# Six early out-projection parts dealt over five token tiles of the retention: 2, 1, 1, 1, 0 and one behind, instead of 1, 1, 1, 0, 0 and three behind

## The chip, the core and the metric

The kernel runs on one core of a Trainium2 chip. The time is the device time of one execution in microseconds (us). TensorE is called PE (its matmuls) and PEld (its weight loads), VectorE DVE, ScalarE ACT, GpSimd POOL and SyncE SP. Each engine takes its instructions strictly in the order of its own program; engines meet at semaphores only.

## What is computed

One inference step of a two-layer trunk over 128 context tokens and 512 latent tokens, model width 1024. The part of the reference that matters here:

```python
h = rms_norm(x, lw['norm1_g']) * (1 + sc1) + sh1
u, vg, ca, cg, rq, rk, rv, rgf, rgb, cq, ckv_raw, kpe = jnp.split(h @ lw['w_in'], splits, axis=-1)
y_a = chunk_spatial_gating(...)
y_b = conformer_conv(...)
y_c, s_f, s_b = bidirectional_retention(rq, rk, rv, rgf, rgb, ...)
y_d, ckv, kpe = latent_attention(...)
x = x + g1 * (jnp.concatenate([y_a, y_b, y_c, y_d], axis=-1) @ lw['w_out'])
h2 = rms_norm(x, lw['norm2_g']) * (1 + sc2) + sh2
x = x + g2 * expert_choice_ffn(h2, ...)
```

The out-projection contracts 1024 mixed columns, a quarter of which (`y_c`) come from the retention. In `bidirectional_retention` each token of each head and direction gets inner (masked scores times values) plus cross (decayed queries times the state before the chunk), then a normalisation over the 64 columns of the head, a gate, and the sum of both directions.

## The kernel before, in words

Tokens are handled in five tiles of 128: tiles 0 to 3 are the latent tokens, tile 4 (`CTX`) the context. After all input projections, the attention and the convolution comes the step `retention`, and after it the step `out`. The order of every engine is written out by hand.

In `retention` PE first makes the state products (L974). Then, for each tile t in the order 0, 1, 2, 3, CTX:

- `ret_scores(t+1)` (L983): the scores of the next tile, into the two `narrow` banks. These banks have to be emptied by DVE first.
- `ret_cross(t)` (L1001): queries times states, into the two `turned` banks. They have to be emptied by ACT first; tile 0 also waits for the states, which DVE computes (L1887). Tile CTX has no cross products.
- `ret_inner(t)` (L1011): masked scores times values, which waits until DVE has masked the scores of this tile (`masked_scores`, L1873).

ACT copies the two halves of the result to `otok` (L1315). DVE then takes a tile through `centre` (L1898 and L1899), `variance` (L1903, on squares that ACT made at L1550) and `ret_finish` (L1909, L1910, L1913 and L1915). DVE's own order in the loop over t is: mask tile t+1, centre tile t, variance of tile t-1, finish tile t-2. Behind the loop stand the variance of the last tile and the finish of the last two. When all five tiles are finished (semaphore `s_yc`), PE turns the result (`turn_rows`, L721), ACT copies it into `yT` (L1315 and L1377), and the remaining out-projection `out_proj` starts.

Six of the eight chunks of the out-projection's contraction (`OTHERS`) don't need the retention. A call `out_part(l, t, u, OTHERS)` multiplies these six for one tile t and one unit u of 256 output columns: six products 128x256 (L1047), called a part below. Every product here is in float32 and shows as two records in the trace, so that a part is x12 there. Six parts are made inside `retention`: units 0 to 2 of tile CTX and units 0 to 2 of tile 0. Their weights (three units of `w_out`) and their `wide` banks are the same wherever they stand. `out_proj` adds the two chunks of the retention to these parts and does the rest.

Of the kernel before, what the change touches and what calls it, by code (L numbers as in the profile page):

```python
# [30 lines left out]
CTX = TS  # L31
# [31 lines left out]
NSTREAM = 3  # L63
# [254 lines left out]
def build(nc, io):  # L318
    ctx = ExitStack()
    with ctx:  # L320
# [3 lines left out]
        def sem(name):  # L324
            return ctx.enter_context(nc.semaphore(name))
# [22 lines left out]
        def par(name, *dims, parts=(0, P)):  # L348
            return carve(par_r, PAT[name][0], *(dims or (PARAMS[name],)), parts=parts)
# [133 lines left out]
        W = Jobs(W_JOBS, 0, 0, sem("wide_done"), [sem("wide_out0"), sem("wide_out1")])  # L483
# [41 lines left out]
        def bank(R, job, rows=P):  # L525

            return {id(W): psW, id(T): psT, id(N): psN}[id(R)][0:rows, R.buf(job), :]
# [18 lines left out]
        def settle(eng):  # L546


            eng.sem_inc(s_passed, 1)
# [127 lines left out]
        def _(pe):  # L677
# [3 lines left out]
            def next_unit(l):  # L681
                n = unit_no[0]
                unit_no[0] += 1
                per_layer, earlier = units_before(n)

                pe.wait_ge(s_unit[n % NSTREAM], (l * per_layer + earlier + 1) * 16)
                return stream[:, n % NSTREAM, :, :]
# [243 lines left out]
            def turn_rows(l, name, rows):  # L931

                for c in range(NG):
                    o = bank(T, f"{name}.{c}")
                    transposes(l, f"{name}.{c}", [(o[:, t * P:(t + 1) * P], rows[:, t, c * P:(c + 1) * P]) for t in range(TS)])
                o = bank(T, f"{name}.p")
                transposes(l, f"{name}.p", [(o[:, c * P:(c + 1) * P], rows[:, CTX, c * P:(c + 1) * P]) for c in range(NG)])
# [22 lines left out]
            def retention(l):  # L960

                pe.wait_ge(s_kdk, 2 * l + 2)
                W.taken(pe, l, "rv.s")
                W.taken(pe, l, "rv.p")
                for t in range(NT):
                    N.claim(pe, l, f"kv.{t}")
                    o = bank(N, f"kv.{t}")
                    dirs = [d for d in range(2) if t == CTX or (t < TS - 1 if d == 0 else t > 0)]
                    for d in dirs:
                        for c in range(NG):  # L970
                            for half in range(2):
                                h = 2 * c + half
                                at = (d * NG + c) * 64
                                ins = mm(o[half * 64:half * 64 + 64, at:at + 64], kdk[:, d, t, h * 64:(h + 1) * 64], rv[:, t, h * 64:(h + 1) * 64], start=True, stop=True)  # L974
                    N.finish(ins)

                def ret_scores(t):
                    for half in range(2):
                        N.claim(pe, l, f"rs.{t}.{half}")
                    for c in range(NG):  # L980
                        for half in range(2):
                            p = slice(half * 64, half * 64 + 64)
                            ins = mm(bank(N, f"rs.{t}.{half}")[:, c * P:(c + 1) * P], kT[p, c, t * P:(t + 1) * P], qT[p, c, t * P:(t + 1) * P], start=True, stop=True)  # L983
                            if c == NG - 1:
                                N.finish(ins)

                def ret_cross(t):
                    if t == 0:
                        pe.wait_ge(s_qtd, 2 * l + 2)
                        pe.wait_ge(s_sret, l + 1)  # L990
                    for half in range(2):
                        T.claim(pe, l, f"ro.{t}.{half}")
                    if t == CTX:
                        return
                    for d in range(2):
                        for c in range(NG):
                            for half in range(2):
                                p = slice(half * 64, half * 64 + 64)
                                first = t == (0 if d == 0 else TS - 1)
                                st = par("s0", 2, NG, NOPE)[p, d, c, :] if first else sret[p, t, d, c, :]  # L1000
                                mm(bank(T, f"ro.{t}.{half}")[:, (d * NG + c) * 64:(d * NG + c + 1) * 64], qTd[p, d, c, t * P:(t + 1) * P], st,  # L1001
                                   start=(d == 0 and c == 0), stop=False)

                def ret_inner(t):
                    for half in range(2):
                        N.taken(pe, l, f"rs.{t}.{half}")
                    for half in range(2):
                        for d in range(2):
                            for c in range(NG):
                                h = 2 * c + half  # L1010
                                ins = mm(bank(T, f"ro.{t}.{half}")[:, (d * NG + c) * 64:(d * NG + c + 1) * 64], sm[:, t % 2, d, half * GW + c * P:half * GW + (c + 1) * P],  # L1011
                                         rv[:, t, h * 64:(h + 1) * 64], start=(t == CTX and d == 0 and c == 0), stop=(d == 1 and c == NG - 1))
                        T.finish(ins)


                ret_scores(0)
                for j in ("pw.0", "pw.1"):
                    W.taken(pe, l, j)
                for j in (LAST_VALUES - 1, LAST_VALUES):
                    N.taken(pe, l, f"pv.{j}")  # L1020
                pe.wait_ge(s_mixed, 2 * l + 2)
                settle(pe)
                out_weights[:] = [next_unit(l) for _ in range(NSTREAM)] + [out3]
                for t in range(NT):
                    if t < NSTREAM:
                        if t == 0:
                            W.claim(pe, l, f"o.{CTX}")
                        out_part(l, CTX, t, OTHERS)
                    if t + 1 < NT:
                        ret_scores(t + 1)  # L1030
                    ret_cross(t)
                    ret_inner(t)
                W.claim(pe, l, "o.0")
                for u in range(NSTREAM):
                    out_part(l, 0, u, OTHERS)
                pe.wait_ge(s_yc, (l + 1) * NT)
                turn_rows(l, "yc", yct)

            RET_CHUNKS = (2 * NG, 2 * NG + 1)
            OTHERS = tuple(k for k in range(KD) if k not in RET_CHUNKS)  # L1040
            ALL = OTHERS + RET_CHUNKS
            out_weights = []

            def out_part(l, t, u, chunks):

                for k in chunks:
                    ins = mm(bank(W, f"o.{t}")[:, u * GW:(u + 1) * GW], yT[:, k, t * P:(t + 1) * P], out_weights[u][:, k, :],  # L1047
                             start=(u % 2 == 0 and k == OTHERS[0]), stop=(u % 2 == 1 and k == RET_CHUNKS[-1]))
                return ins
# [27 lines left out]
            def out_proj(l):  # L1077
# [3 lines left out]
                for i, t in enumerate(OUT_TILES):  # L1081
                    chunks = RET_CHUNKS if i < 2 else ALL
                    if i >= 2:
# [226 lines left out]
        def _(act):  # L1310
# [110 lines left out]
            def scales_out(l, j):  # L1421

                dst, _, scales_ = value_parts(j)
                N.wait(act, l, f"pv.{j}")
                A(dst, scales_, ACT.Identity).then_inc(s_scales_out, 1)
# [13 lines left out]
            for l in range(DEPTH):  # L1439
                for s in STEPS:  # L1440
                    kind, _, arg = s.partition(":")
                    if kind == "mod" and int(arg.split("-")[0]) >= MOD_FIRST:
                        modulation(l, *map(int, arg.split("-")))
# [225 lines left out]
        def _(dve):  # L1669
# [395 lines left out]
            for l in range(DEPTH):  # L2065
                l_[0] = l
                chain.start_layer(l)
                for s in STEPS:
                    kind, _, arg = s.partition(":")
                    if s == f"mod:0-{MOD_FIRST}":  # L2070
                        for which, u in mod_order(0, MOD_FIRST):
# [249 lines left out]
```

## Time and profile before

| what | us |
|---|---|
| median of 3 runs (2109.42 to 2115.57) | 2111.23 |
| time of the profiled execution | 2113.24 |
| span of its instructions | 2111.4 |
| PE busy | 1960.2 (93% of the span) |
| DVE busy | 525.9 (25%) |
| ACT busy | 471.9 (22%) |
| mean granted PE clock | 0.965 of full |

The mean shares say little about the change: it touches a stretch of some 40 us in each of the two layers, 366 to 407 us and 1404 to 1445 us after the span's start. Times below are counted from that start. "Granted clock" is the share of PE's full clock: 1.00 is 2.4 GHz and 0.50 is 1.2 GHz; a value between is a stretch that holds both.

### The profile page before, as it was taken

Reading aid. Unit: us, or ns where it says so; the run is one execution under the profiler, and the core shown is the slowest. Engines: PE = TensorE matmul, PEld = TensorE weight load, DVE = VectorE, ACT = ScalarE, POOL = GpSimd, SP = SyncE. Lnnn points to the kernel's source line nnn. Section 1 sums busy time; section 2 is a strip of 40 time slices with the busy share of each in tenths; the row PEclk is TensorE's granted clock in tenths of the full one; section 3 lists DMA queues with packets and bytes.
Section 4 is the critical chain, followed back from the end, with each engine's and each line's share of the span. In section 5 each row is a group of like instructions: output and inputs, shape, how many; then the busy total and the mean of one; then the engine's idle time right before and its main releaser. Section 6 shows DMA issues by size and latency. Waiting matters only on the chain.

```text
span 2111.4 us, 36634 instructions
## 1 busy us (share of the span) xinstructions
PE 1960.2 (93%) x15008; PEld 1099.3 (52%) x15008; DVE 525.9 (25%) x1193; ACT 471.9 (22%) x1031; POOL 150.5 (7%) x124
## 2 busy tenths in 40 slices
PE   5999999994999999999979999989879999999995
PEld 3756677882434444343456656778634443434342
DVE  1257122624111110111121841245421111111112
ACT  2232233222212111111131223332321111212112
POOL 0000001000010110101000000000001101011110
PEclk9999899996999999999989999999889999999998
DMA  9213123147899999999943122225449999999997
GB/s 307 84 58 120 41 81 103 68 175 285 327 390 393 385 394 389 390 393 390 388 143 119 64 80 80 68 76 207 171 179 384 392 391 390 392 390 394 386 397 250
DMA packets 210040, 533.78 MB, mean 253 GB/s; under 512 B 17072, under 2 KB 99376, under 8 KB 209712
## 3 DMA queue, kind: packets, MB, share of 16 engines
q1 hardware_dynamic: 191824, 493.52, 61.5%
q0 software_dynamic: 12288, 23.07, 5.1%
q10 hardware_dynamic: 5856, 16.16, 1.9%
q8 instruction: 53, 0.87, 0.2%
q14 instruction: 19, 0.16, 0.0%
HBM read 506.59 MB, written 26.12 MB: 252 GB/s over the span
## 4 chain that ended last, share of the span: by engine, by line
PE 68%; DMA 14%; SPq 8%; DVE 4%; issue 3%; ACT 2%; ACTq 0%; DVEq 0%; POOLq 0%
PE wide L1169 13%; DMA ring<-w_up 12%; PE wide L765 9%; PE wide L755 8%; PE wide L1177 7%; SPq L595 7%; PE wide L1047 7%; PE narrow L1200 6%; PE wide L1213 3%; PE turned L721 2%; PE wide L882 1%; PE narrow L701 1%; PE narrow L1070 1%; PE narrow L918 1%; PE wide L1188 1%
## 5 line engine op out<-in xcount | busy, mean ns | idle before, releaser
L1169 PE MATMUL wide<-ring,ht 128*64 128x512 f32 x2048 | 454.9, 599 | 9.5 <-DMA ring<-w_up 4.9
L1169 PEld LDWEIGHTS wide<-ring,ht 128*64 128x64 f32 x2048 | 143.7, 138 | 305.2 <-issue 278.5
L1177 PE MATMUL wide<-ring,ht 128*32 128x256 f32 x4096 | 234.3, 380 | 0.0
L1200 PE MATMUL narrow<-ring,ht 128*64 128x512 f32 x1024 | 233.8, 598 | 0.0
L2034 DVE TENSOR_TENSOR ht<-ht,wide 128x512 f32<-128x512 f32 x64 | 35.5, 554 | 680.4 <-ACT ht L1625 460.0
L765 PE MATMUL wide<-stream,ht 128*128 128x256 f32 (+1 forms) x960 | 192.4, 362 | 3.5 <-DVE ht L1704 3.5
L1177 PEld LDWEIGHTS wide<-ring,ht 128*32 128x32 f32 x4096 | 126.5, 110 | 108.2 <-issue 31.3
L765 PEld LDWEIGHTS wide<-stream,ht 128*128 128x128 f32 x960 | 169.4, 190 | 24.2 <-issue 4.0
L755 PE MATMUL wide<-ht,stream 128*128 128x128 f32 (+1 forms) x640 | 178.4, 441 | 0.0
L1625 ACT ACTIVATE ht<-wide 128x512 f32<-128x512 f32 x32 | 19.1, 597 | 623.4 <-PE wide L1169 623.4
L2200 POOL DMA_INDIRECT moe_sums<-ht x64 | 99.5, 1554 | 773.9 <-DVE ht L2051 695.5
L755 PEld LDWEIGHTS wide<-ht,stream 128*128 128x128 f32 x640 | 99.1, 198 | 72.6 <-issue 72.6
L1200 PEld LDWEIGHTS narrow<-ring,ht 128*64 128x64 f32 x1024 | 67.8, 136 | 118.4 <-issue 115.8
L1213 PE MATMUL wide<-ring,ht 128*32 128x256 f32 x2048 | 117.1, 381 | 0.0
L1047 PE MATMUL wide<-stream,xn_yt 128*128 128x256 f32 x480 | 112.9, 391 | 1.6 <-ACT xn_yt L1377 1.6
L1315 ACT ACTIVATE ring<-wide 128x640 f32<-128x640 f32 (+7 forms) x56 | 40.2, 721 | 286.9 <-PE wide L765 156.2
L1047 PEld LDWEIGHTS wide<-stream,xn_yt 128*128 128x128 f32 x480 | 92.3, 196 | 14.6 <-ACT xn_yt L1315 2.0
L1779 DVE SCALAR_TENSOR_TENSOR ring<-ring,param_cols 128x670 f32<-128x670 f32 x120 | 99.4, 916 | 0.0
L1213 PEld LDWEIGHTS wide<-ring,ht 128*32 128x32 f32 x2048 | 63.3, 110 | 64.4 <-issue 26.0
L1617 ACT ACTIVATE ht<-turned,mod_cols,scale 128x64 f32<-128x64 f32 (+1 forms) x256 | 74.2, 394 | 9.1 <-PE turned L1160 8.7
L2051 DVE SCALAR_TENSOR_TENSOR ht<-narrow,ht 128x512 f32<-128x512 f32 x32 | 24.0, 750 | 183.7 <-PE narrow L1200 183.7
L2042 DVE TENSOR_SCALAR ht<-turned,scale,mod_cols 128x64 f32<-128x64 f32 (+1 forms) x256 | 60.9, 311 | 18.8 <-PE turned L1160 18.8
(263 smaller groups left out, 1576.8 us busy)
## 6 DMA issues: line engine op xcount, KB each, us to landing
ring<-w_gate SPq DMA_DIRECT2D x256, 512.0 KB, 12.5
ring<-w_up SPq DMA_DIRECT2D x256, 512.0 KB, 14.1
ring<-w_down SPq DMA_DIRECT2D x128, 1024.0 KB, 19.7
stream<-w_mod SPq DMA_DIRECT2D x38, 1024.0 KB, 5.5
stream<-w_in SPq DMA_DIRECT2D x20, 1024.0 KB, 7.4
ring<-w_mod SPq DMA_DIRECT2D x10, 1024.0 KB, 12.0
stream<-w_out SPq DMA_DIRECT2D x6, 1024.0 KB, 5.9
moe_sums<-x ACTq DMA_DIRECT2D x10, 512.0 KB, 6.8
```

The source lines that it names most:

```text
L595: sp.dma_start(ring[:, k, i, :], src.rearrange("l e p n -> (l e p) n")).then_inc(s_slot[k], 16)
L755: ins = mm(o[:, lo:hi], w[:, k, c * P:(c + 1) * P], hT[:, k, lo:hi], start=(k == 0), stop=(k == KD - 1))
L765: ins = mm(o[:, n * width:(n + 1) * width], src[:, k, t * P:(t + 1) * P], w[:, k, 0:width], start=(k == 0), stop=(k == KD - 1))
L1047: ins = mm(bank(W, f"o.{t}")[:, u * GW:(u + 1) * GW], yT[:, k, t * P:(t + 1) * P], out_weights[u][:, k, :], start=(u % 2 == 0 and k == OTH ...
L1169: ins = mm(psW[h * 64:(h + 1) * 64, 0, w * HALFW:(w + 1) * HALFW], xT[:, k, 0:CAPS], ring[:, k, w, h * HALFW:(h + 1) * HALFW], start=(k == ...
L1177: ins = mm(psW[q * STRIP:(q + 1) * STRIP, 1, w * QW:(w + 1) * QW], xT[:, k, CAPS:SLOTS], ring[:, k, w, q * QW:(q + 1) * QW], start=(k == 0 ...
L1200: ins = mm(psN[c * 64:(c + 1) * 64, 0, :], hmT[:, j, h_ * 64:(h_ + 1) * 64], ring[:, KD + k // 2, k % 2, c * HALFW:(c + 1) * HALFW], start ...
L1213: ins = mm(psW[q * STRIP:(q + 1) * STRIP, 1, HALFW:HALFW + QW], hmpT[:, j, q_ * STRIP:(q_ + 1) * STRIP], ring[:, KD + k // 2, k % 2, q * Q ...
L1617: ins = A(xT[:, k, lo:lo + n], bank(T, job)[:, k * GROWS + lo:k * GROWS + lo + n], ACT.Identity, scale=A2[:, k, s_:s_ + 1], bias=modT[:, 3 ...
L1779: ins = V.scalar_tensor_tensor(cacc[:, c, :], src, w[:, c, k:k + 1], cacc[:, c, :], ALU.mult, ALU.add)
L2042: ins = V.tensor_scalar(xT[:, 4 + k, lo:lo + n], bank(T, job)[:, k * GROWS + lo:k * GROWS + lo + n], A2[:, 4 + k, s_:s_ + 1], modT[:, 3 * ...
L2200: Q.indirect_dma_start(dst, bass.IndirectOffsetOnAxis(tables[:, j, e:e + 1], 0), src, None, compute_op=ALU.add).then_inc(s_added, 16)
```

## The change

A table `FILL` says which parts stand in front of which tile's other work: two in front of tile 0, one in front of tiles 1, 2 and 3, none in front of CTX. One part of tile 0 stays behind the last tile. Before, one part stood in front of tiles 0, 1 and 2, and three behind the last tile. No instruction is added or taken away.

```diff
                 for t in range(NT):
-                    if t < NSTREAM:
-                        if t == 0:
-                            W.claim(pe, l, f"o.{CTX}")
-                        out_part(l, CTX, t, OTHERS)
+                    if t == 0:
+                        W.claim(pe, l, f"o.{CTX}")
+                    if t == 2:
+                        W.claim(pe, l, "o.0")
+                    for tile, u in FILL[t]:
+                        out_part(l, tile, u, OTHERS)
                     if t + 1 < NT:
                         ret_scores(t + 1)
                     ret_cross(t)
                     ret_inner(t)
-                W.claim(pe, l, "o.0")
-                for u in range(NSTREAM):
-                    out_part(l, 0, u, OTHERS)
+                out_part(l, 0, 2, OTHERS)
                 pe.wait_ge(s_yc, (l + 1) * NT)
                 turn_rows(l, "yc", yct)

+            FILL = (((CTX, 0), (CTX, 1)), ((CTX, 2),), ((0, 0),), ((0, 1),), ())
```

The order of PE at the head of the loop over tiles, before. `narrow<-ring` are scores (tile 0, then tile 1), `turned<-` the cross and inner products of tile 0, `wide<-stream,xn_yt` the parts.

```order
L983 MATMUL narrow<-ring 128x128 x4
L1047 MATMUL wide<-stream,xn_yt 128x256 x6
L983 MATMUL narrow<-ring 128x128 x4
L1001 MATMUL turned<-param_cols,ht 128x64 x4
L1001 MATMUL turned<-ht 128x64 x4
L1011 MATMUL turned<-ring 128x64 x8
```

The same place after the change, where the line of a part has become L1048.

```order
L983 MATMUL narrow<-ring 128x128 x4
L1048 MATMUL wide<-stream,xn_yt 128x256 x12
L983 MATMUL narrow<-ring 128x128 x4
L1001 MATMUL turned<-param_cols,ht 128x64 x4
L1001 MATMUL turned<-ht 128x64 x4
L1011 MATMUL turned<-ring 128x64 x8
```

The scores of tile 1, and all that stands behind them, now have two parts ahead of them instead of one.

The order of PE at the end of the loop, before: the inner products of tile 2, the scores of CTX, the cross products of tile 3, the inner products of tiles 3 and CTX in one row (x16), three parts in one row (x18), and the turning of the result (L721).

```order
L1011 MATMUL turned<-ring 128x64 x8
L983 MATMUL narrow<-ring 128x128 x4
L1001 MATMUL turned<-ht 128x64 x4
L1001 MATMUL turned<-param_cols,ht 128x64 x4
L1011 MATMUL turned<-ring 128x64 x16
L1047 MATMUL wide<-stream,xn_yt 128x256 x18
L721 MATMUL turned<-const_cols,ring 128x128 x10
```

The same place after the change.

```order
L1011 MATMUL turned<-ring 128x64 x8
L1048 MATMUL wide<-stream,xn_yt 128x256 x6
L983 MATMUL narrow<-ring 128x128 x4
L1001 MATMUL turned<-ht 128x64 x4
L1001 MATMUL turned<-param_cols,ht 128x64 x4
L1011 MATMUL turned<-ring 128x64 x16
L1048 MATMUL wide<-stream,xn_yt 128x256 x6
L721 MATMUL turned<-const_cols,ring 128x128 x10
```

One part moved in front of the scores of CTX and the products of tile 3; one part, not three, stands between the last inner products and the turning.

## Rows read from the trace of the kernel before

**Rows 1.** Chain that ended last, layer 0: start us, us, engine, output, line

```profile
366.13 2.83 PE wide L1047 x12
368.96 0.65 PE narrow L983 x8
369.60 0.69 issue
...
371.40 1.93 PE turned L1011 x16
373.33 2.65 PE wide L1047 x12
...
376.62 0.84 PE turned L1001 x16
...
389.99 1.42 DVE ring L1873 x4
391.55 3.34 PE turned L1011 x16
394.89 9.78 PE wide L1047 x36
...
407.19 8.01 PE wide L1047 x36
```

**Rows 2.** Timeline, layer 0's retention: start, us, engine, line, operation, [idle before <-releaser]

```profile
385.49 0.38 ACT L1315 ACTIVATE ring<-turned 128x256 f32<-128x256 f32 x1 [0.51 <-PE turned L1011]
385.97 0.69 DVE L1898 TENSOR_REDUCE stats<-ring 128x8 f32<-128x512 f32 x1 [1.77 <-ACT ring L1315]
...
389.09 0.38 ACT L1315 ACTIVATE ring<-turned 128x256 f32<-128x256 f32 x1 [0.50 <-PE turned L1011]
...
391.32 0.68 DVE L1898 TENSOR_REDUCE stats<-ring 128x8 f32<-128x512 f32 x1
...
403.88 0.42 DVE L1915 TENSOR_TENSOR ring<-ring 128x256 f32<-128x256 f32 x1
```

**Rows 3.** Busy time by stretch, layer 0: stretch, us, engines (instructions), PEclk, DMA share, GB/s

```profile
388.90:391.50 2.60, 0.15 (x2) 0.01 (x1) 2.57 (x8) 0.38 (x1) 0.00 (x0) 1.00 0.00 0
391.50:394.90 3.40, 3.35 (x17) 3.38 (x18) 3.30 (x7) 1.17 (x3) 0.00 (x0) 0.56 0.00 0
394.90:399.00 4.10, 4.10 (x11) 3.27 (x12) 3.96 (x9) 1.28 (x3) 0.00 (x0) 0.54 0.71 231
399.00:404.70 5.70, 5.70 (x29) 4.93 (x28) 5.43 (x16) 0.30 (x1) 0.00 (x0) 1.00 0.07 22
404.70:408.00 3.30, 2.06 (x14) 1.57 (x13) 0.21 (x2) 1.89 (x4) 0.00 (x0) 1.00 0.00 0
...
421.00:440.00 19.00, 19.00 (x105) 17.12 (x105) 4.81 (x11) 3.61 (x9) 0.00 (x0) 1.00 1.01 411
```

**Rows 4.** Timeline, layer 1's retention

```profile
1432.28 10.01 PE L1047 MATMUL wide<-stream,xn_yt 128*128 128x256 f32 x36
...
1441.47 0.42 DVE L1915 TENSOR_TENSOR ring<-ring 128x256 f32<-128x256 f32 x1
```

**Rows 5.** Chain that ended last: like work on PE with and without a wait before

```profile
471.97 0.56 PE turned L721 x4
...
479.06 1.03 PE turned L721 x4
...
517.29 16.07 PE wide L1169 x64
...
552.96 13.88 PE wide L1169 x64
...
1547.33 16.46 PE wide L1169 x64
```

**Rows 6.** Timeline, layer 0, PE ahead of the experts

```profile
513.72 1.30 PE L1160 MATMUL turned<-const_cols,xn_yt 80*128 80x80 f32 x8 [8.00 <-issue]
```

**Rows 7.** Waits of SP's queue, 468 to 520 us: who waited for whom

```profile
SPq L549 <- PE narrow L701: 7.9, 1, 7.9
```

## The prediction

> **What bounds the kernel now.** The change moves PE work within one stretch of each layer, so the means of the page are of no help; I read that stretch, first by the chain of work that ended last, then by the timeline, then by its busy time and clock in short pieces. From the first part on, the chain runs on PE for tiles 0 to 2 [rows 1]. It then leaves PE: DVE centres tile 2 at 385.97 and comes, after other work, to masking the scores of CTX (389.99 to 391.41), for which PE stands still before the last inner products at 391.55. From there the chain is on PE again: inner products 3.34 us, three parts 9.78 us, up to 404.67.
>
> That last piece of the chain is almost a tie, and this decides the case. DVE ends its last row at 403.88 + 0.42 = 404.30 [rows 2], 0.37 us before PE is through with its three parts. In layer 1 it is 1441.89 for DVE and 1442.29 for PE, 0.40 apart [rows 4]. And DVE is not idle on the way: in the four stretches from 388.9 to 404.7 us it is busy 2.57 of 2.60, 3.30 of 3.40, 3.96 of 4.10 and 5.43 of 5.70 us [rows 3]. The turning of the result needs both engines, so PE's three parts are slow work that lies wholly beside DVE's.
>
> Why they are slow shows in the same rows: after PE's wait the granted clock is 0.56 and 0.54, that is 1.2 GHz for most of the time, and 1.00 later. Three parts at the 2.65 us that one takes in the loop [rows 1] are 7.95 us, not 9.78; and the inner products of CTX take 3.34 us where a tile's take 1.93. The wait and the low clock together make PE 2.6 + 1.41 + 1.83 = 5.8 us later, and DVE's work hides nearly all of it.
>
> **What the change costs and gives, one layer.** The work on each engine stays the same.
>
> *Two parts ahead of tile 0.* Before, one part runs from 366.13 for 2.83 us, then the scores of tile 1 (0.65), then 0.69 us of waiting for the states, and the inner products of tile 0 start at 371.40 [rows 1]. With a second part of 2.65 us the scores of tile 1 end at 366.13 + 2.83 + 2.65 + 0.65 = 372.26, the states are there, cross products of 0.84 us follow as for tile 1, and inner products start at 373.10: **1.70 us later**. The wait for the states hides the other 0.95.
>
> *Tiles 1 and 2* keep one part each, so PE keeps its pace and the 1.70 us. DVE waits for these tiles, not PE for DVE: before it centres tile 2 it is idle 1.77 us for ACT's copy, which had waited for PE [rows 2]. So centring tile 2 is 1.70 us later too.
>
> *A part ahead of tile 3.* Now the inner products of tile 3 end 1.70 + 2.65 = 4.35 us later. Before, ACT's copy of them ends at 389.09 + 0.38 = 389.47; DVE, which starts 0.10 us behind such a copy (385.49 + 0.38 to 385.97), could have centred tile 3 at 389.57, but was busy until 391.32 [rows 2]. After, the copy ends at 393.82 and DVE can start at 393.92. DVE itself is ready at 391.32 + 1.70 = 393.02, so it now waits 0.9 us for PE where it waited for nothing. Centring tile 3 is 393.92 - 391.32 = **2.60 us later**.
>
> *The end of DVE.* From 391.32 to 404.30 DVE has 13 us of its own work without a gap worth mentioning, and nothing in it got shorter. It ends at 406.90. PE follows a DVE result after 0.14 us (391.41 to 391.55), so the turning starts at 407.04 instead of 404.67: **+2.37 us**; in layer 1, with 1441.89 + 2.60 + 0.14 against 1442.29, +2.34.
>
> *What goes on PE.* DVE masks the scores of CTX 1.70 us later, from 391.69 to 393.11, which is before ACT has emptied the banks of tile 3 (393.82). The inner products of CTX need both, so they start at about 393.9, right behind those of tile 3 (ACT's last copy starts when these end, 389.09 + 4.35 = 393.44). PE's wait of 2.6 us is down to some 0.5, and the clock has no cause to fall. The inner products end at 395.9, the one part at 398.5. Then PE has nothing for **8.5 us** until 407.04.
>
> *The clock after that wait.* The wait of 2.6 us brought 1.2 GHz [rows 3]; in the stretch from 404.7 to 408, where PE works 2.06 of 3.30 us, the clock stays at 1.00. A wait of 8.5 us is far beyond the first. So I expect the low clock at the turning, and now on the path. Four transposes take 1.03 instead of 0.56 us there [rows 5]. There are two groups of four and one of two, with ACT's copies partly beside them: +0.9 us (0.5 if only the first group counts, 1.2 if all ten do). The first rows of the out-projection are then a long stretch of matmuls behind short transposes and a gap, as the first expert's are: 16.07 and 16.46 us where the same work takes 13.88 at full clock [rows 5], so 2.19 and 2.58 us lost; I take **2.4**. The bounds: nothing, if the clock stays up as it does at 404.7; and 1.41 + 1.83 = 3.2 us, the loss of the other row.
>
> PE has no wait in the out-projection that could take this in: it is busy 8.01 us without a break from 407.19 [rows 1], and 19.00 of 19.00 from 421 to 440 [rows 3].
>
> *Sum.* 2.37 + 0.9 + 2.4 = 5.7 us per layer, 11.3 us for both. The profiled execution took 2113.24 us, so 2124.5; the median of the runs is 2.0 us lower, so **2122.5 us**. A measurement of this kernel can tell about 0.3%, or 6.3 us.
>
> **A rule against the change.** The Trainium skill (TensorE: Matmul & The Clock Gate, HAM oscillation) says that a wait of PE between two bursts of matmuls lets its clock fall, so that the next burst starts at half rate, and that bursts should be kept together. The trace agrees for the wait of 2.6 us (0.56 behind it) and not for the short gaps after 404.7 (1.00). By that rule alone, with the DVE delay left out, the sum would be 2 x (0.9 + 2.4) = 6.6 us and the median 2117.8.
>
> **Rivals.**
> - *Only the DVE delay counts.* The clock stays up through the wait, or comes back before the out-projection starts: 2 x 2.36 = 4.7 us, 2115.9. For it: 1.00 at 404.7 to 408. Against it: 0.56 behind a wait a third as long. It counts as no change. 0.15.
> - *The delay is taken in later.* In layer 0 PE waits 8.00 us before the experts' first rows [rows 6]; if what it waits for keeps its time, layer 0 loses nothing and only layer 1's 5.6 us remain: 2116.9, also no change. Against it: SP's queue waits 7.9 us there for PE's modulation products [rows 7], which stand behind the out-projection and move with it, and so do the transfers that SP issues next. 0.09.
> - *Faster.* The chain names PE from 391.55 on, and the change takes PE's wait and low clock away: 5.8 us per layer, 2099.6. It decides whether DVE could end that much sooner. Its centring of tile 3 at 391.32 would have to start at 385.5, before ACT has even the copy of tile 3 in hand (389.09) [rows 2]. With DVE where it is, the most to be had is the 0.37 and 0.40 us of the tie, far under what can be measured. 0.04.
> - That the parts don't move is excluded: the order of PE shows them in their new places.
>
> **How the numbers follow.** My forecast has 0.72. Its own range comes from the bounds: at least 2 x (2.36 + 0.5 + 1.1) = 7.9, where 1.1 is half of the smaller loss seen, and at most 2 x (2.36 + 1.2 + 3.2) = 13.5, so 2119.1 to 2124.7; with some 2 us for the runs' own spread, 2117 to 2127. To leave out no more than 2 in 10, the range takes in the two cases of no change: **2115.3 to 2126.8**. Slower by over 0.3% has 0.72, the same 0.24 (0.15 + 0.09), faster 0.04.
>
> **What the new profile would show.** The inner products of tile 0 start 1.7 us later, after no wait for the states. DVE idles about 0.9 us for ACT before it centres tile 3, and has no gap after. The granted clock is 1.00 through the last inner products. PE then waits some 8.5 us, released by DVE's last row (now L1916), and the turning and the first rows of the out-projection stand at 0.5. I am wrong if DVE ends no later than 404.5 after the same start, if the clock at the turning is 1.00, or if the wait before the experts in layer 0 shrinks by what the retention lost.

## The result, and the profile after

The changed kernel took 2117.06 us (median of 20 runs, 2113.21 to 2124.82), the kernel before 2108.73 us beside it (20 runs, 2103.58 to 2118.86). The ratio is 1.0039 with a 95% interval of 1.0029 to 1.0048, that is 8.3 us slower (6.1 to 10.1). The change made the kernel slower, by less than the 11.3 us of the sum: neither the 11.3 us nor the 5.6 us of the rival in which layer 0's loss is taken in lies within 6.1 to 10.1. The profiled execution took 2119.58 us, span 2117.8, PE busy 1960.2 us as before.

First the chain of work that ended last, layer 0 after the change, to be held against [rows 1]. The stretch starts 1.58 us later in this execution (first part at 367.71, before 366.13).

```profile
367.71 5.42 PE wide L1048 x24
373.13 0.65 PE narrow L983 x8
...
374.62 1.93 PE turned L1011 x16
...
395.24 0.70 DVE stats L1899
...
408.28 1.96 PE turned L721 x8
...
411.70 10.82 PE wide L1048 x36
```

Counted from the first part, the inner products of tile 0 start at 6.91 (before 5.27), the turning at 40.57 (38.54), the first long row of the out-projection at 43.99 (41.06), and it ends at 54.81 (49.07). The layer loses 5.74 us there: 2.03 up to the turning, 0.90 in the turning and 2.81 in the row behind it. From 395.24 to 408.14 the chain is DVE's, where before it was PE's.

The timeline shows why, beside [rows 2].

```profile
392.72 2.00 PE L1011 MATMUL turned<-ring 128*128 128x64 f32 x16
...
394.76 0.38 ACT L1316 ACTIVATE ring<-turned 128x256 f32<-128x256 f32 x1 [0.51 <-PE turned L1011]
...
395.24 1.97 PE L1011 MATMUL turned<-ring 128*128 128x64 f32 x16 [0.52 <-ACT ring L1316]
395.24 0.69 DVE L1899 TENSOR_REDUCE stats<-ring 128x8 f32<-128x512 f32 x1 [0.63 <-ACT ring L1316]
...
407.71 0.42 DVE L1916 TENSOR_TENSOR ring<-ring 128x256 f32<-128x256 f32 x1
...
408.28 2.62 PE L721 MATMUL turned<-const_cols,ring 128*128 128x128 f32 x10 [8.42 <-DVE ring L1916]
```

At 395.24 DVE waits 0.63 us for ACT before it centres tile 3, where it waited for nothing before; PE's wait ahead of the last inner products is down from 2.5 to 0.52 us; and PE waits 8.42 us for DVE's last row before it turns the result. The busy time in stretches gives the clock, beside [rows 3].

```profile
394.00:397.00 3.00, 2.48 (x23) 2.37 (x23) 2.34 (x5) 0.94 (x3) 0.00 (x0) 1.00 0.02 5
...
400.00:403.00 3.00, 0.00 (x0) 0.00 (x0) 2.90 (x7) 0.90 (x2) 0.00 (x0) 1.00 0.61 215
403.00:406.00 3.00, 0.00 (x0) 0.00 (x0) 2.90 (x8) 0.30 (x1) 0.00 (x0) 0.63 0.00 0
...
408.20:411.70 3.50, 2.60 (x10) 1.89 (x11) 0.51 (x3) 1.99 (x4) 0.00 (x0) 0.50 0.00 0
411.70:415.00 3.30, 3.30 (x8) 2.67 (x9) 0.00 (x0) 0.00 (x0) 0.00 (x0) 0.50 0.00 0
...
418.00:422.50 4.50, 4.50 (x23) 3.91 (x23) 1.38 (x2) 0.15 (x1) 0.00 (x0) 1.00 0.08 26
```

DVE works through PE's wait (2.90 of 3.00 us), the clock goes to 1.2 GHz within it and stays there in the turning and the first 3.3 us of the out-projection. Before, the low clock stood in PE's three parts, beside DVE's work; now it stands on the path.

But twice 5.7 is 11.4 us, and the span grew by 6.4 us, the median by 8.3. Outside the two layers' stretches little changed: layer 0's retention starts 1.58 us later, and the way from its first expert to layer 1's retention is 1.04 us shorter. What came back of the loss shows further on. In each layer the last logits of the router were made at the low clock before; these are their rows in the chain of the kernel before, layer 0 and layer 1.

```profile
473.39 3.20 PE narrow L1070 x16
...
1511.02 3.17 PE narrow L1070 x16
```

The same rows after the change, about 1 us shorter.

```profile
480.71 2.17 PE narrow L1071 x16
...
1518.38 2.18 PE narrow L1071 x16
```

That gain does not last. PE's last rows ahead of its wait for the gathered rows lose 0.8 us of it again, here in the chain of layer 0, before and after.

```profile
501.30 3.54 PE wide L1141 x16
504.84 0.57 PE wide L1148 x16
505.41 0.31 PE narrow L1298 x2
```

```profile
507.59 3.71 PE wide L1142 x16
511.30 1.01 PE wide L1149 x16
512.31 0.52 PE narrow L1299 x2
```

Where that wait begins, 5.54 us of the loss are still there in layer 0 and 5.46 in layer 1. What else comes back does so in the wait itself. In layer 1 it goes from 0.97 to 0.38 us, again before and after.

```profile
1544.32 0.75 PE L1160 MATMUL turned<-const_cols,xn_yt 80*128 80x80 f32 x8 [0.97 <-issue]
```

```profile
1550.88 0.74 PE L1161 MATMUL turned<-const_cols,xn_yt 80*128 80x80 f32 x8 [0.38 <-issue]
```

And in layer 0 the wait for the first gathered rows ahead of the experts, 8.00 us in [rows 6], is 3.62 us. These are the timelines of SP, POOL and PE there, first of the kernel before, then after.

```profile
499.94 3.22 SPq L590 DMA_DIRECT2D param_cols<-params  x1
...
502.88 1.09 POOL L2197 DMA_INDIRECT xn_yt<-moe_rows,ht  x1 [25.48 <-DVE ht L2027]
```

```profile
507.60 2.85 SPq L590 DMA_DIRECT2D param_cols<-params  x1
509.16 1.09 POOL L2198 DMA_INDIRECT xn_yt<-moe_rows,ht  x1 [25.48 <-DVE ht L2028]
...
516.46 1.30 PE L1161 MATMUL turned<-const_cols,xn_yt 80*128 80x80 f32 x8 [3.62 <-issue]
```

The gather is issued 1.56 us behind the load of the next layer's parameters, before 2.94 us, and its rows reach PE 7.3 us after the issue, before 10.8 us.

### The profile page after: what moved, and what is told of

The parts are those of the page before. It is cut to its first block, busy times and chain, and to the rows that moved or that the text cites. A ratio compares the mean times of both kernels' runs of the same rounds, so it can differ in the third digit from the quotient of the medians.

```text
span 2117.8 us, 36634 instructions
## 1 busy us (share of the span) xinstructions
PE 1960.2 (93%) x15008; PEld 1099.5 (52%) x15008; DVE 525.9 (25%) x1193; ACT 472.3 (22%) x1031; POOL 150.7 (7%) x124
## 4 chain that ended last, share of the span: by engine, by line
PE 69%; DMA 13%; SPq 8%; DVE 5%; issue 3%; ACT 2%; ACTq 0%; DVEq 0%; POOLq 0%
PE wide L1170 13%; DMA ring<-w_up 11%; PE wide L765 9%; PE wide L755 8%; PE wide L1178 7%; SPq L595 7%; PE wide L1048 7%; PE narrow L1201 6%; PE wide L1214 3%; PE turned L721 2%; PE wide L882 1%; PE narrow L701 1%; PE narrow L918 1%; PE wide L1189 1%; PE narrow L1071 1%
## 5 line engine op out<-in xcount | busy, mean ns | idle before, releaser
L1048 PE MATMUL wide<-stream,xn_yt 128*128 128x256 f32 x480 | 114.6, 394 | 1.6 <-ACT xn_yt L1378 1.6
L1048 PEld LDWEIGHTS wide<-stream,xn_yt 128*128 128x128 f32 x480 | 92.5, 197 | 15.0 <-ACT xn_yt L1316 2.4
L721 PE MATMUL turned<-const_cols,ring 128*128 128x128 f32 (+2 forms) x268 | 44.5, 304 | 22.5 <-DVE ring L1916 16.9
```

The costliest lines, as they stand in the source:

```text
L721: ins = nc.tensor.transpose(o, i, ident[0:i.shape[0], 0:i.shape[0]])
```

## The experiments

Every kernel differs from the changed one in `FILL`, which has one more entry for what stands behind the last tile, unless more is said; where the first part of tile 0 moves, the claim of its weights moves with it or stands ahead of it. The orders are written as the parts ahead of tiles 0, 1, 2, 3, CTX and behind: before is 1, 1, 1, 0, 0 | 3, the change 2, 1, 1, 1, 0 | 1. The expectations of the first three kernels below and of the one with four parts behind count the stretch from the first part (before 49.1 us), the others and the tables from the scores of tile 0 that precede it (before 49.6 us); both end where the first long row of the out-projection does. Each row of a table is one trace, layer 0 / layer 1. Its times are starts in the timeline, where a row can begin some 0.2 us before the chain lets it (the turning before at 404.50, in the chain at 404.67), and DVE's end is the start of its next instruction, some 0.08 us before the end of its last row. A ratio with an interval is the one on record; it need not be the quotient of the two medians beside it.

**One part ahead of tile 3 alone (1, 1, 1, 1, 0 | 2).**

```diff
+FILL = (((CTX, 0),), ((CTX, 1),), ((CTX, 2),), ((0, 0),), (), ((0, 1), (0, 2)))
```

> Parts dealt 1, 1, 1, 1, 0 and two behind: the part ahead of tile 3 without the second one ahead of tile 0. Measured per layer from the start of the first part to the end of the first long row of the out-projection (before 49.1 us, changed kernel 54.8). Theory (DVE's chain sets the end, then the clock): tile 0 to 2 unmoved; DVE waits some 0.5 us for ACT before it centres tile 3 and ends about 0.5 us later than before; PE waits some 5 us before the turning, the clock is at 0.5 there, and the stretch is 49.1 + 0.3 + 3.7 = 53.1 us. Rival (DVE's delay is the whole price): 49.4 us with the clock at 1.00 at the turning.

**A second part ahead of tile 0 alone (2, 1, 1, 0, 0 | 2).**

```diff
+FILL = (((CTX, 0), (CTX, 1)), ((CTX, 2),), ((0, 0),), (), (), ((0, 1), (0, 2)))
```

> Parts dealt 2, 1, 1, 0, 0 and two behind: the second part ahead of tile 0 without the one ahead of tile 3. Theory: inner products of tile 0 start 1.65 us later than before, DVE stays that much late to its end, PE still waits some 2.9 us for the masks of the last tile, so that the clock falls already there; the two parts behind then end some 3 us before DVE, and the turning starts 1.4 us later than before. The stretch is 50.5 us if the clock is back by the turning and 54.2 if it is not. Rival (the wait for the states at tile 0 hides the second part): turning no later than before, 49.1 us.

**A part in PE's wait ahead of the last inner products (1, 1, 1, 0, 1 | 2).**

```diff
+FILL = (((CTX, 0),), ((CTX, 1),), ((CTX, 2),), (), ((0, 0),), ((0, 1), (0, 2)))
```

> Parts dealt 1, 1, 1, 0, 1 and two behind: one part goes into the wait of PE ahead of the last inner products, and nothing ahead of tiles 0 to 3 changes. Theory: DVE ends where it did (within 0.1 us), no wait and full clock at the last inner products, but PE then waits some 5.5 us before the turning and the clock falls there: turning 0.2 us earlier than before, stretch 49.1 - 0.2 + 3.7 = 52.6 us, so 7 us slower in both layers together less what is given back later (ratio 1.002 to 1.0035). Rival (only DVE's delay counts): stretch 48.9 us, ratio 1.000.

What the traces gave, in us from the scores of tile 0:

| order | DVE ends | turning starts | first long row starts | it ends |
|---|---|---|---|---|
| before | 38.82 / 38.80 | 39.10 / 39.11 | 41.79 / 41.80 | 49.64 / 49.64 |
| change | 41.07 / 41.02 | 41.30 / 41.25 | 44.72 / 44.67 | 55.38 / 55.32 |
| 1, 1, 1, 1, 0, 2 behind | 39.44 / 42.79 | 39.67 / 43.02 | 43.09 / 45.98 | 52.57 / 56.41 |
| 2, 1, 1, 0, 0, 2 behind | 40.77 / 40.68 | 41.00 / 40.91 | 44.43 / 44.25 | 53.94 / 53.87 |
| 1, 1, 1, 0, 1, 2 behind | 38.71 / 38.72 | 38.94 / 38.95 | 42.37 / 42.37 | 52.12 / 52.45 |

The part ahead of tile 3 alone makes DVE 0.62 us late in layer 0, the second part ahead of tile 0 alone 1.95 and 1.88 us, both together 2.25 and 2.22. The rival at tile 0 (the wait for the states hides it) is out. The price of the low clock was put too high each time: these two stretches were expected to grow by 4.0 and 5.1 us, and grew by 2.9 (layer 0) and by 4.3 and 4.2. In layer 1 of the first kernel the clock fell within the loop, at tile 0 and 1, which no theory had; the inner products of tile 1 came 3.35 us late and DVE with them, so that layer tells nothing of the part ahead of tile 3.

The third kernel has no DVE delay at all, and loses 2.5 and 2.8 us per layer. The turning in layer 0, and the busy time in stretches from PE's wait over the turning into the first long row:

```profile
401.72 2.62 PE L721 MATMUL turned<-const_cols,ring 128*128 128x128 f32 x10 [5.59 <-DVE ring L1917]
```

```profile
396.00:401.70 5.70, 0.13 (x1) 0.01 (x1) 5.43 (x16) 0.30 (x1) 0.00 (x0) 0.74 0.02 9
401.70:405.20 3.50, 2.65 (x11) 1.94 (x11) 0.49 (x2) 1.99 (x4) 0.00 (x0) 0.50 0.00 0
405.20:408.00 2.80, 2.80 (x7) 2.27 (x8) 0.00 (x0) 0.00 (x0) 0.00 (x0) 0.50 0.00 0
```

So the price of the low clock alone is shown, about a us under the 3.5 us expected. Its time was 2116.48 us beside 2109.95 us, ratio 1.0037 (1.0023 to 1.0052): more than the 5.3 us of its trace, which lie within the interval. The rival in which only DVE's delay counts (1.000) is out. The times alone don't tell this kernel from the change (1.0039), though its trace loses half as much; the two prices are told apart by the traces.

**PE kept busy in the wait.** The changed order, with products in PE's wait whose result is not used.

```diff
+                for i in range(16):
+                    k = OTHERS[i % len(OTHERS)]
+                    mm(psN[:, 0, 0:GW], yT[:, k, 0:P], out_weights[0][:, k, :], start=True, stop=True)
                 pe.wait_ge(s_yc, (l + 1) * NT)
```

> The changed kernel with 16 more products 128x256 on PE (7.1 us at full clock, their result is not used) behind the last part, in the wait of 8.4 us ahead of the turning. Theory (two prices: 2.0 us of DVE delay, and the clock at the turning and after it): PE is through some 1.3 us before DVE, the turning starts where it does in the changed kernel (41.3 us after the scores of tile 0), the clock is 1.00, ten transposes take 1.5 us and the first long row 8.0 us, so that the stretch to the next turning is 51.9 us instead of 55.0 (before 49.7), and the kernel is 4 to 5 us slower than before (ratio 1.002) where the changed one is 8 us slower. Rival (the clock has no part in it): 55 us as before, ratio 1.004.

> The changed kernel once more, timed beside the run with PE kept busy. Theory: stretch 55 us in both layers, ratio 1.004; 3 us per layer above the one with PE kept busy. The wait for the first gathered rows in layer 0 is 7.6 to 8.1 us if the gather is issued 1.8 us or more behind the parameter load, and about 3.6 us if less.

Timeline of PE with the added products (L1039), layer 1, and the stretch of its first long row:

```profile
1428.45 7.07 PE L1039 MATMUL narrow<-stream,xn_yt 128*128 128x256 f32 x32
1437.06 1.06 PE L721 MATMUL turned<-const_cols,ring 128*128 128x128 f32 x8 [1.53 <-DVE ring L1920]
...
1439.77 4.51 PE L1052 MATMUL wide<-stream,xn_yt 128*128 128x256 f32 x12 [0.81 <-ACT xn_yt L1382]
```

```profile
1437.00:1439.70 2.70, 1.47 (x10) 1.05 (x10) 0.49 (x2) 1.89 (x4) 0.00 (x0) 1.00 0.00 0
1439.70:1443.00 3.30, 3.23 (x8) 2.61 (x9) 0.00 (x0) 0.00 (x0) 0.00 (x0) 0.54 0.02 5
```

The turning is back at full clock and its time (the long row starts 2.71 us behind it, not 3.42). But then, with short transposes and gaps behind it, the clock fell at the start of the long row, and the stretch is 53.50, not 51.9. In layer 0 the clock held through turning and row (7.85 us, as before); there it had fallen at the last inner products, and the added products ended after DVE (turning at 43.00, stretch 53.54). So the mechanism showed in pieces, and 1.5 us of the 3 were got back. In time it made no difference that could be told: 2116.09 us, 1.0045 (1.0029 to 1.0061), beside the changed kernel's 2117.64 us, 1.0033 (1.0015 to 1.0050). The expected ratio of 1.002 was missed.

**The changed kernel's second trace, and the parameter load.** Two kernels move the load of the next layer's parameters behind the loop over experts, one with the order before, one with the changed order.

```diff
-                    N.taken(sp, l, f"modc.{MOD_UNITS - 1}")
-                    settle(sp)
-                    load_params(l + 1)
                 with sp.Fori(1, EXPERTS) as e:
...
                 if more:
+                    N.taken(sp, l, f"modc.{MOD_UNITS - 1}")
+                    settle(sp)
+                    load_params(l + 1)
                     for u in range(NSTREAM, MOD_FIRST):
```

> The changed kernel once more, for a second trace. In its first trace the retention and the first out-projection row lost 5.7 us in each layer, but the span grew by 6.4 us only; in layer 0 PE's wait for the first gathered rows ahead of the experts was 3.62 us instead of 8.00. Theory (the gather, which is issued 1.6 us after the parameter load instead of 2.9, is served ahead of part of that load): the same again, a wait of 3 to 5 us and a distance of about 1.6 us. Rival (chance of one execution): a wait near 8 us with the same distance.

> The kernel before, with the load of the next layer's parameters (1.85 MB) moved behind the loop over experts, so that it doesn't stand ahead of the first gather in layer 0. Theory (the wait of 8.00 us there is the queue of transfers, the parameters last among them): the wait falls to between 1 and 4 us and the kernel is 4 to 7 us faster (ratio 0.997 to 0.998). Rival (the wait has another cause): 8 us and ratio 1.000.

> The changed kernel with the same move of the parameter load. Theory: with the wait in layer 0 as short as in the kernel before with this move, nothing is given back there, and the difference of the two is the loss of both layers, 10 to 12 us (this one's ratio to the kernel before 1.002 to 1.004). Rival: the difference stays at the 8 us that the change costs with the load in its place.

The second trace of the changed kernel, layer 0:

```profile
391.45 2.97 PE L1011 MATMUL turned<-ring 128*128 128x64 f32 x16 [0.52 <-ACT ring L1317]
...
503.54 2.85 SPq L590 DMA_DIRECT2D param_cols<-params  x1
...
505.36 1.08 POOL L2199 DMA_INDIRECT xn_yt<-moe_rows,ht  x1 [25.48 <-DVE ht L2029]
...
516.38 1.30 PE L1162 MATMUL turned<-const_cols,xn_yt 80*128 80x80 f32 x8 [7.62 <-issue]
```

The last inner products took 2.97 us here, 1.97 in the first trace: the clock had fallen behind a wait of 0.52 us. The distance from the load to the gather is 1.82 us and the wait 7.62; the trace taken later (with the timed run above) has 1.58 and 6.12, where about 3.6 was expected of so short a distance. So the short wait of the first trace is not the rule, and a short distance does not alone make it. Over all traces with the load in its place the wait is 7.1 to 8.2 us at distances from 2.05 us up (before and six other orders) and 3.62, 5.36, 6.12 and 7.62 us at 1.56 to 1.84 us (the changed order, and with PE kept busy). The changed order brings the gather nearer to the load, and the wait is shorter there, by an amount that varies.

With the load moved, the kernel before has this wait:

```profile
506.11 1.30 PE L1161 MATMUL turned<-const_cols,xn_yt 80*128 80x80 f32 x8 [3.46 <-issue]
```

That part of the theory holds: the parameters stand ahead of the gather. The time did not follow: 2111.34 us beside 2107.99, ratio 1.0012 (0.9997 to 1.0026) instead of 0.997 to 0.998. From the first expert of layer 0 to the scores of tile 0 of layer 1 its trace has 888.9 us, against 881 to 886 in the others, so in this trace what was saved at the gather is gone again on the way to layer 1. That moving the load costs it there is not shown: the other kernel with the load moved has 882.1 us. The changed order with the load moved took 2117.81 us (1.0041, 1.0024 to 1.0057), 6.5 us above, where 10 to 12 were expected; both have intervals of some 3 us to either side, so the times settle nothing about what is given back. The traces say more. This is the wait of the changed order with the load moved:

```profile
510.36 1.30 PE L1162 MATMUL turned<-const_cols,xn_yt 80*128 80x80 f32 x8 [3.59 <-issue]
```

With 3.46 and 3.59 us the wait is the same for both orders, and layer 0 gives nothing back: its stretch loses 4.26 us (49.77 and 54.03), and up to the first expert's first row it has lost 4.37 (148.59 and 152.96, from the scores of tile 0). So in this pair, one trace each, nothing comes back in layer 0 when the parameters don't stand ahead of the gather.

**Parts taken away from tiles 1 to 3 (1, 0, 0, 0, 1 | 4; then 1, 0, 1, 0, 1 | 3; then two products a tile).** If early parts delay DVE, fewer of them ahead of tiles 1 to 3 should make the kernel faster than before.

```diff
+FILL = (((CTX, 0),), (), (), (), ((CTX, 1),), ((CTX, 2), (0, 0), (0, 1), (0, 2)))
```

> Parts dealt 1, 0, 0, 0, 1 and four behind: DVE gets its scores and products sooner, as no part stands ahead of tiles 1 to 3, and PE has 4 parts for the time in which DVE finishes. Theory: DVE ends some 4.1 us earlier than before, PE is through with its parts within 0.6 us of that, the clock holds, and the stretch is some 45 us: 8 us faster in both layers together (ratio 0.996). Rival: without the parts the small products of tiles 1 to 3 don't hold the clock; at 1.2 GHz they take twice as long, DVE waits for them, the four parts take up to 20 us, and the stretch is no shorter than 49 us.

```diff
+FILL = (((CTX, 0),), (), ((CTX, 1),), (), ((CTX, 2),), ((0, 0), (0, 1), (0, 2)))
```

> Parts dealt 1, 0, 1, 0, 1 and three behind. The run with 1, 0, 0, 0, 1 and four behind had the clock fall within the loop in layer 1 (inner products of tile 3 took 3.67 us), and that layer's stretch was 49.2 - 0.5 us, no gain. Theory: a part ahead of tile 2 holds the clock in both layers; DVE ends 2.7 us earlier than before, PE 3 us ahead of it; if the clock survives that wait the stretch is 46.5 us in each layer and the kernel 5 us faster (0.9975), if it falls at the turning it is 49 us and the kernel is no faster. Rival: the clock falls within the loop as before, 49 us or more.

```diff
+FILL = (((CTX, 0, (0, 1, 2, 3, 6, 7)),), ((CTX, 1, (0, 1)),), ((CTX, 1, (2, 3)),), ((CTX, 1, (6, 7)),), ((CTX, 2, (0, 1)),),
+        ((CTX, 2, (2, 3, 6, 7)), (0, 0, OTHERS), (0, 1, OTHERS), (0, 2, OTHERS)))
```

> Six products ahead of tile 0, two ahead of each of tiles 1, 2, 3 and CTX, and 22 behind. Theory (an early part costs DVE's chain, so parts belong behind the last tile as long as PE ends with DVE, and a few products per tile hold the clock): DVE ends 2.5 to 3 us earlier than before, PE some 1 us before it, the clock holds, and the stretch is 46 to 47 us in both layers; 6 us faster (ratio 0.997). Rival: two products per tile don't hold the clock; inner products of tiles 2 to CTX take over 3 us in a layer and its stretch is 49 us or more.

| order | DVE ends | turning starts | first long row ends | median, ratio to before |
|---|---|---|---|---|
| before | 38.82 / 38.80 | 39.10 / 39.11 | 49.64 / 49.64 | |
| 1, 0, 0, 0, 1, 4 behind | 34.55 / 37.70 | 34.77 / 38.63 | 47.02 / 49.16 | 2103.06, 0.9975 (0.9958 to 0.9991) |
| 1, 0, 1, 0, 1, 3 behind | 36.26 / 40.92 | 36.49 / 41.14 | 49.25 / 53.97 | 2111.54, 1.0011 (0.9995 to 1.0028) |
| two products a tile | 35.29 / 41.72 | 35.52 / 41.95 | 46.08 / 54.03 | 2102.04, 0.9960 (0.9939 to 0.9980) |

The first and the last are faster than both kernels. In layer 0 DVE ends 4.3, 2.6 and 3.5 us earlier than before, as the theory has it, and the second shows its other half: PE waits 3.01 us ahead of the turning, the clock falls, and the gain is gone. The first keeps 2.6 of its 4.3 us: its turning runs at full clock behind a wait of 0.42 us, but the long row behind it then takes 9.53 us, the first 3.5 of them at a granted clock of 0.51.

```profile
396.78 1.06 PE L721 MATMUL turned<-const_cols,ring 128*128 128x128 f32 x8 [0.42 <-DVE ring L1916]
...
399.50 4.51 PE L1048 MATMUL wide<-stream,xn_yt 128*128 128x256 f32 x12 [0.81 <-ACT xn_yt L1378]
```

In layer 1 the clock fell within the loop in all three traces, as the rivals had it (the first kernel's stretch is 48.5 us from its first part, where its rival said 49 or more). This is the last kernel there, PE's timeline and two stretches of busy time:

```profile
1399.87 2.93 PE L1011 MATMUL turned<-ring 128*128 128x64 f32 x16
1402.59 2.02 PE L1049 MATMUL wide<-stream,xn_yt 128*128 128x256 f32 x4
...
1407.30 3.67 PE L1011 MATMUL turned<-ring 128*128 128x64 f32 x16
```

```profile
1399.80:1402.80 3.00, 3.00 (x20) 2.93 (x18) 0.26 (x1) 0.38 (x1) 0.00 (x0) 0.65 0.00 0
1402.80:1407.30 4.50, 4.50 (x29) 3.55 (x29) 2.80 (x6) 1.01 (x2) 0.00 (x0) 0.50 0.01 4
```

PE is busy without a gap from 1399.8 to 1407.3, and at 1.2 GHz for most of it. This layer's stretch lost 4.4 us against before, yet the median of the runs is 6.7 us better. The profiled execution was the slowest of its eight (2108.79 us; the fastest 2096.82), so most executions must do better than the trace; no trace of such a one was taken.

## Why the prediction was right, and where its sum was off

- **The tie and DVE's chain.** Right. PE's three parts lay beside DVE's work; with PE free earlier, DVE's last row releases the turning, after a wait of 8.42 us (forecast 8.5).
- **Two parts ahead of tile 0.** Right. Inner products 1.64 us later (forecast 1.70); with this alone DVE ends 1.95 and 1.88 us late, a little more than tile 0 is.
- **A part ahead of tile 3.** DVE's wait for ACT came as forecast, 0.63 us (0.9). Tile 3's inner products are 4.1 us later (25.74 against 21.66 from the scores of tile 0), not 4.35: the inserted part cost 2.45 us there, not 2.65. With it the turning starts 2.03 us later by the chain, not 2.37.
- **The clock.** Right in place, and its price is shown without any DVE delay by the part in PE's wait (2.5 and 2.8 us). The turning lost 0.90 us (0.9), the row behind it 2.81 us (2.4, bounds 0 and 3.2). In the four traces of the changed order with the load moved or not, this row takes 9.3 to 10.7 us in eight layers, before 7.85, so the loss is 1.4 to 2.8 us and varies with the execution. Two points are less simple than the forecast. It had 1.00 through the last inner products, for want of a long wait; in two of those eight layers they took 2.97 and 2.96 us behind a wait of 0.52 us, where the others took 1.97. And a long wait is not the only way to a slow row: with waits of 0.42, 1.28 and 1.53 us ahead of it (four parts behind in layer 0, two products a tile in layer 1, PE kept busy in layer 1) the turning took what it takes at full clock (2.7 us) and the row still 9.4 to 9.5 us; two products a tile had the wait of 1.28 us in layer 0 too, and there the row took 7.85. What else decides is open.
- **The sum per layer.** 5.74 and 5.68 us in the first trace, forecast 5.7; 5.28, 5.40, 5.73 and 5.24 in the two further traces of the changed kernel.
- **What is given back.** This is the term that was mis-sized: the forecast put it at nothing, and gave 0.09 to a rival in which layer 0's loss is taken in whole. In the three traces of the changed kernel nearly all of the loss is still there where PE's wait for the gathered rows begins: 5.54, 5.25 and 5.59 us in layer 0, 5.46, 5.32 and 5.19 in layer 1. Then the wait is shorter, in layer 0 by 4.38, 0.38 and 1.88 us (before 8.00), in layer 1 by 0.59, 0.59 and 0.49 (before 0.97). From the scores of tile 0 to the first expert's first row the changed kernel takes 153.04, 156.76 and 155.60 us in layer 0, before 151.89, and 149.17, 149.03 and 149.01 in layer 1, before 144.31. That leaves a loss of 1.2 to 4.9 us in layer 0 (mean 3.2) and of 4.7 to 4.9 in layer 1 (mean 4.8), 8.0 us together. The measured 8.3 is close to it; with one trace of the kernel before, and layer 0 as uneven as this, so close a match is in part luck. The argument against the rival, that all transfers there move with PE, was too coarse: in the first trace SP's parameter load moved by more than the gather did (7.66 against 6.28 us), and so the distance between them shrank. The sign of being wrong that the prediction named, a wait before the experts that shrinks by what the retention lost, came true in good part in that trace (4.38 of 5.74 us) and little in the second (0.38 of 5.28).
- **The time itself.** 2117.06 us beside a forecast of 2122.5. Of the 5.4 us between them some 2.5 are the base: 2111.23 was the median of three runs, twenty gave 2108.73. The measured time lies at the very edge of the forecast's own 2117 to 2127, and the range reached further down only to take in the two cases of no change. It stands next to the 2116.9 of the rival with layer 0 taken in, but by luck: counted from the measured base that rival would have had 2114.4.
- **The rivals.** Only DVE's delay: out, by the part in the wait (no delay, 1.0037). The delay taken in later: true in part, by an amount that varies. Faster: out. What makes the logits' clock better, and how much of the gather's wait one should expect, is not settled; the parameter load was shown to be part of that wait, no more.

## What to carry to other kernels

Where two engines' work ends in a near tie ahead of a joint step, look which of them can still be moved: filler for one engine's wait, taken from its last stretch, gains nothing if the other engine sets the end, and costs what it delays in the other's inputs. Put filler where the engine that takes it waits anyway and nobody waits for what stands behind it; even there it can move the wait to a worse place, as the part ahead of the last inner products did (2.5 and 2.8 us lost). And a wait of PE that ends right ahead of critical matmuls costs more than the same wait ahead of hidden ones, since the low clock comes behind it.

## What the runs showed that was not expected

- A PE busy 4.50 of 4.50 us stood at a granted clock of 0.50 within the loop. The clock fell ahead of the last tile in layer 1 of four kernels (the first experiment and the three last ones), and in none of the traces of the order before or of the change.
- A gather of 80 rows that was issued 1.6 to 2.9 us behind a load of 1.85 MB reached PE 7.3 to 11.0 us after its issue. Without that load its wait on PE was 3.46 instead of 8.00 us.
- Executions differ by several us in parts that no order here touches: from the first expert of layer 0 to the scores of tile 0 of layer 1 the traces have 881.0 to 886.1 us with the load in its place. A single span does not tell 5 us in this kernel.
